# Beta folded in by mask products and TensorE broadcasts instead of a DRAM round trip, and a sum of squares accumulated in PSUM

**Trace summary.** The page is one execution under the profiler, slowest core; times in us unless marked ns, Lnnn a source line. Parts: engine busy times, 40 slices in busy tenths (PEclk is TensorE's granted clock), DMA queues, the critical chain, the costliest instruction groups (busy, mean ns, idle before and its releaser), DMA issues.

```text
span 1580.3 us, 34673 instructions
## 1 busy us (share of the span) xinstructions
PE 1568.6 (99%) x12667; PEld 1535.6 (97%) x12667; DVE 1162.4 (74%) x1920; ACT 888.7 (56%) x1396; POOL 64.1 (4%) x60
## 2 busy tenths in 40 slices
PE   9999999999999999999999999999999999999999
PEld 8989899999999998899999999999999999999999
DVE  7879877766569698777665668888756757688863
ACT  5565656555455665665554565666545456466653
POOL 3101001000000110010000000000010000100000
PEclk9999999999999999999999999999999999999999
DMA  6744254655646542457666546466565545656563
GB/s 197 218 150 121 68 160 148 199 169 170 184 142 180 154 138 81 134 161 219 197 189 187 176 137 182 152 200 185 181 186 184 167 136 161 190 156 200 183 189 120
DMA packets 274545, 262.79 MB, mean 166 GB/s; under 512 B 20537, under 2 KB 272869, under 8 KB 274451
## 3 DMA queue, kind: packets, MB, share of 16 engines
q1 hardware_dynamic: 272883, 257.49, 52.8%
q0 software_dynamic: 1376, 3.87, 0.9%
q10 hardware_dynamic: 192, 0.14, 0.0%
HBM read 256.70 MB, written 3.43 MB: 165 GB/s over the span
## 4 chain that ended last, share of the span: by engine, by line
PE 88%; DVE 8%; issue 2%; ACT 2%; DMA 0%; DVEq 0%; ACTq 0%
PE lin L557 24%; PE lin L560 24%; PE lin L565 23%; PE aux L923 6%; PE lin L923 3%; PE lin L611 3%; DVE wL L544 2%; PE lin L644 1%; PE lin L582 1%; DVE nT L2582 1%; DVE nL L2587 1%; PE aux L560 1%; PE aux L557 0%; PE aux L565 0%; DVE ML L2225 0%
## 5 line engine op out<-in xcount | busy, mean ns | idle before, releaser
L535 ACT ACTIVATE wH<-stage 128x1024 fp32r<-128x1024 f32 x488 | 493.5, 1049 | 459.5 <-PE lin L560 318.0
L544 DVE TENSOR_TENSOR wL<-stage,wH 128x1024 fp32r<-128x1024 f32 x488 | 571.8, 1215 | 127.5 <-PE lin L565 67.7
L557 PE MATMUL lin<-nH,wH 128*128 128x256 f32 (+2 forms) x2256 | 558.1, 286 | 0.8 <-DVE u L2631 0.6
L560 PE MATMUL lin<-nL,wH 128*128 128x256 f32 (+2 forms) x2256 | 553.3, 284 | 0.0
L557 PEld LDWEIGHTS lin<-nH,wH 128*128 128x128 f32 x2256 | 424.4, 188 | 4.2 <-issue 2.2
L560 PEld LDWEIGHTS lin<-nL,wH 128*128 128x128 f32 x2256 | 425.5, 189 | 0.9 <-issue 0.7
L565 PE MATMUL lin<-nH,wL 128*128 128x256 f32 (+2 forms) x2256 | 294.9, 283 | 0.0
L565 PEld LDWEIGHTS lin<-nH,wL 128*128 128x128 f32 x2256 | 281.5, 188 | 0.0
L557 PE MATMUL lin<-aH,wH 128*128 128x256 f32 (+1 forms) x704 | 172.4, 284 | 0.0
L560 PE MATMUL lin<-aL,wH 128*128 128x256 f32 (+1 forms) x704 | 172.2, 284 | 0.0
L560 PEld LDWEIGHTS lin<-aL,wH 128*128 128x128 f32 x704 | 132.8, 189 | 0.0
(11 more groups left out here) (421 smaller groups left out, 2151.5 us busy)
## 6 DMA issues: line engine op xcount, KB each, us to landing
stage<-in_w_up SPq DMA_DIRECT2D x88, 512.0 KB, 4.7
stage<-in_ffn_w_up SPq DMA_DIRECT2D x88, 512.0 KB, 4.5
stage<-in_w_in SPq DMA_DIRECT2D x52, 512.0 KB, 4.7
stage<-in_w_down SPq DMA_DIRECT2D x40, 512.0 KB, 3.7
stage<-in_ffn_w_down SPq DMA_DIRECT2D x40, 512.0 KB, 4.4
stage<-in_w_gate SPq DMA_DIRECT2D x32, 512.0 KB, 4.6
stage<-in_even_w_in SPq DMA_DIRECT2D x24, 512.0 KB, 4.6
stage<-in_w_out SPq DMA_DIRECT2D x16, 512.0 KB, 4.0
```

The source lines that it names most:

```text
L535: nc.scalar.activation(wH[:, s, ks, 0:n], stage[:, s, ks, 0:n], ACT.Copy).then_inc(sem["whi"], 1)
L544: nc.vector.tensor_tensor(wL[:, s, ks, 0:n], stage[:, s, ks, 0:n], wH[:, s, ks, 0:n].bitcast(F32), ALU.subtract).then_inc(sem["wlo"], 1)
L557: mm = nc.tensor.matmul(banks[b][0:rows_, 0:width], wH[:, s, k, cols], xh, start=start and n == 0, stop=False)
L560: mm = nc.tensor.matmul(banks[b][0:rows_, 0:width], wH[:, s, k, cols], xl, start=False, stop=False)
```

**Starting point.**

- median of 3 runs: 1580.92 us (1579.39 to 1582.13)
- profiled execution: its time, its span: 1582.13 us, 1580.3 us
- TensorE (PE) busy: 1568.6 us, 99%
- VectorE (DVE) busy: 1162.4 us, 74%
- ScalarE (ACT) busy: 888.7 us, 56%
- chain that ended last, by engine: PE 88%, DVE 8%, issue 2%, ACT 2%
- granted TensorE clock: 0.998

**Reference program.**

```python
beta = jax.nn.sigmoid(b.astype(f32))                      # one rate per token and head
m = jnp.where(strict, bc[..., None] * kk * decay, 0.0)
lhs = m + jnp.eye(CHUNK, dtype=f32)
rhs = jnp.concatenate([vc * bc[..., None], kc * (bc * jnp.exp(gcum))[..., None]], axis=-1)
sol = lax.linalg.triangular_solve(lhs, rhs, left_side=True, lower=True, unit_diagonal=True)
...
mu = jnp.mean(o, axis=-1, keepdims=True)                  # retention, 4 heads of 512
var = jnp.mean(jnp.square(o - mu), axis=-1, keepdims=True)
o = (o - mu) * lax.rsqrt(var + EPS) * gn_gain.astype(jnp.float32)
```

**Patch.** Beta is now taken from `ab`, where it lies by token, and stays there: ScalarE and VectorE make the sigmoid (`bt`, `beta`), and the DRAM tensors `logits`, their six DMAs per layer and the 68-row beta are gone. VectorE spreads beta over a diagonal (`bdiag`), a new product with ones per block (`bb0`, `bb1`, `bb2`) broadcasts it over the partitions, and `MT` is first beta times decay, then times the keys' product. The diagonal of `B` is ones, set once. The finished `A[b]` is multiplied by beta by token, and `new_values` waits for that. In the retention layer VectorE's four additions are gone, and the product with ones accumulates the four pieces of each head in PSUM.

```diff
-    + ["gb0", "gb1"] + ["kk0", "qk0", "kk1", "qk1"] + ["gb2", "kk2", "qk2"]
+    + ["gb0", "bb0", "gb1", "bb1"] + ["kk0", "qk0", "kk1", "qk1"] + ["gb2", "bb2", "kk2", "qk2"]
...
+        bdiag, free_at = blocks("bdiag", free_at)
...
-        beta, o = tile("beta", [SYSTEMS, META], o)
+        bt, o = tile("bt", [P, 3, 4], o)
+        beta, o = tile("beta", [P, 3, 4], o)
...
-                sp.wait_ge(sem["iab"], at("iab", l, 1))
-                for b in range(3):
-                    n = TB[b][1]
-                    sp.dma_start(bass.AP(logits[b], 0, [[n, 4], [1, n]]), iab[NARROW - 4:NARROW, tok(b)]).then_inc(sem["rates_out"], 16)
-                sp.wait_ge(sem["rates_out"], at("rates_out", l, 48))
-                for b in range(3):
-                    sp.dma_start(systems(beta, b), bass.AP(logits[b], 0, [[META, 4 * (TB[b][1] // META)], [1, META]])).then_inc(sem["rates_in"], 16)
...
                     n = TB[b][1]
-                    pe.wait_ge(sem["gt"], at("gt", l, 2 + b))
-                    mm(begin(f"gb{b}", l)[:, 0:4 * n], ones[0:n, :], gtri[b].rearrange("p h c -> p (h c)")).then_inc(filled(f"gb{b}"), 1)
+                    for name, src, count in ((f"gb{b}", gtri, 2 + 2 * b), (f"bb{b}", bdiag, 3 + 2 * b)):
+                        pe.wait_ge(sem["gt"], at("gt", l, count))
+                        mm(begin(name, l)[:, 0:4 * n], ones[0:n, :], src[b].rearrange("p h c -> p (h c)")).then_inc(filled(name), 1)
...
-                    pe.wait_ge(*(read(f"A{b}", l) if b else (sem["a_back"], at("a_back", l, 48))))
+                    pe.wait_ge(sem["ab_ready"], at("ab_ready", l, b + 1))
...
             for h in range(4):
-                pe.wait_ge(sem["osum"], h // 2 + 1)
-                mm(begin(f"ow{h}", L)[:, 0:SEQ], ones, sq16[:, 4 * h, :]).then_inc(filled(f"ow{h}"), 1)
+                pe.wait_ge(sem["osq"], h + 1)
+                ps = begin(f"ow{h}", L)
+                for e in range(4):
+                    t = mm(ps[:, 0:SEQ], ones, sq16[:, 4 * h + e, :], e == 0, e == 3)
+                t.then_inc(filled(f"ow{h}"), 1)
...
-                f(gl[:, :, :], gl[:, :, :], Ln, bias=one_col).then_inc(sem["sp_ln"], 1)
+                f(gl[:, :, :], gl[:, :, :], Ln, bias=one_col)
+                f(bt[:, :, :], ab[:, :, 12:16], Exp, scale=-1.0).then_inc(sem["sp_ln"], 1)
...
-                act.wait_ge(sem["rates_in"], at("rates_in", l, 48))
-                f(beta[:, :], beta[:, :], Exp, scale=-1.0).then_inc(sem["rates_exp"], 1)
...
+            v.memset(B.rearrange("p j c -> p (j c)")[:, 0:META * META:META + 1], 1.0)
...
+                own.done(v.tensor_scalar(bt[:, :, :], bt[:, :, :], 1.0, None, ALU.add))
+                own.wait()
+                v.reciprocal(beta[:, :, :], bt[:, :, :]).then_inc(sem["beta"], 1)
                 dve.wait_ge(sem["tables_in"], 32)
                 dve.wait_ge(sem["gt"], at("gt", l, 1))
+                dve.wait_ge(sem["beta"], at("beta", l, 1))
                 for b in range(3):
                     n = TB[b][1]
-                    v.tensor_tensor(gtri[b], bf(const("upto", n, n), 1, [n, 4, n]), bf(gg[0:n, b, :], 2, [n, 4, n]), ALU.mult).then_inc(sem["gt"], 1)
+                    for mask, src, spread in ((const("upto", n, n), gg, gtri), (ident[0:n, 0:n], beta, bdiag)):
+                        v.tensor_tensor(spread[b], bf(mask, 1, [n, 4, n]), bf(src[0:n, b, :], 2, [n, 4, n]), ALU.mult).then_inc(sem["gt"], 1)
...
                     own.done(v.tensor_tensor(decay[b], decay[b], bf(const("upto", n, n), 1, [n, 4, n]), ALU.mult))
+                    own.wait()
+                    dve.wait_ge(*full(f"bb{b}", l))
+                    v.tensor_tensor(MT[b], bank(f"bb{b}")[0:n, 0:4 * n].rearrange("p (h c) -> p h c", h=4), decay[b], ALU.mult).then_inc(emptied(f"bb{b}"), 1)
...
-                    own.wait()
-                    v.tensor_tensor(MT[b], bank(f"kk{b}")[0:n, 0:4 * n].rearrange("p (h c) -> p h c", h=4), decay[b], ALU.mult).then_inc(emptied(f"kk{b}"), 1)
+                    dve.wait_ge(*read(f"bb{b}", l))
+                    v.tensor_tensor(MT[b], bank(f"kk{b}")[0:n, 0:4 * n].rearrange("p (h c) -> p h c", h=4), MT[b], ALU.mult).then_inc(emptied(f"kk{b}"), 1)
...
-                    own.done(v.tensor_copy(B.rearrange("p j c -> p (j c)")[:, 0:META * META:META + 1], beta[:, :]))
-                    own.done(v.tensor_tensor(part[:, 0:META // 2], u, beta[:, 0:META:2], ALU.mult))
-                    own.wait()
-                    own.done(v.scalar_tensor_tensor(x, part[:, 0:META // 2], -1.0, beta[:, 1:META:2], ALU.mult, ALU.mult))
+                    own.done(v.tensor_scalar(x, u, -1.0, None, ALU.mult))
...
-                dve.wait_ge(sem["rates_exp"], at("rates_exp", l, 1))
-                own.done(v.tensor_scalar(beta[:, :], beta[:, :], 1.0, None, ALU.add))
-                own.wait()
-                own.done(v.reciprocal(beta[:, :], beta[:, :]))
...
+                dve.wait_ge(sem["a_back"], at("a_back", l, 48))
+                v.tensor_tensor(A[0], A[0], bf(beta[0:META, 0, :], 2, [META, 4, META]), ALU.mult).then_inc(sem["ab_ready"], 1)
...
                     v.tensor_tensor(x, x, bank(f"A{b}")[0:HALF, 0:4 * HALF].rearrange("p (h c) -> p h c", h=4), ALU.subtract).then_inc(emptied(f"A{b}"), 1)
+                    dve.wait_ge(*read(f"A{b}", l))
+                    v.tensor_tensor(A[b], A[b], bf(beta[:, b, :], 2, [P, 4, P]), ALU.mult).then_inc(sem["ab_ready"], 1)
...
-            split_lo(dve, M_O + O_G + 1, 0)
-            for two in range(2):
-                dve.wait_ge(sem["osq"], 2 * two + 2)
-                x = sq16[:, 8 * two:8 * two + 8, :].rearrange("p (h c) t -> p h c t", h=2)
-                own.done(v.tensor_tensor(x[:, :, 0:2, :], x[:, :, 0:2, :], x[:, :, 2:4, :], ALU.add))
-                own.wait()
-                v.tensor_tensor(x[:, :, 0, :], x[:, :, 0, :], x[:, :, 1, :], ALU.add).then_inc(sem["osum"], 1)
-            split_lo(dve, M_O + O_G + 1, 1)
+            for s in range(2):
+                split_lo(dve, M_O + O_G + 1, s)
```

More of the change, by code:

```diff
@@ L214 @@
     "conv": 12, "silu": 3, "sq_heads": 2, "sq_att": 1, "sq_ik": 1, "rn": 4, "qk_unit": 2, "att_unit": 3,
-    "sp_in": 1, "sp_ln": 1, "gt": 4, "eg": 4, "dec": 3, "kdx": 1, "qe": 1,
-    "rates_out": 3 * 16, "rates_in": 3 * 16, "rates_exp": 1, "rope_cos": 4, "rope_sin": 4, "swapped": 2 * 4 * 16, "rope": 4, "score": 6, "ml": 2 * len(UPPER), "mt_out": 3 * 16, "mt_in": 3 * 16, "solved": 1, "bt_out": 2 * 16, "b_out": 3 * 16, "x_back": 2 * 16, "a_back": 3 * 16,
+    "sp_in": 1, "sp_ln": 1, "gt": 7, "eg": 4, "dec": 3, "kdx": 1, "qe": 1,
+    "beta": 1, "rope_cos": 4, "rope_sin": 4, "swapped": 2 * 4 * 16, "rope": 4, "score": 6, "ml": 2 * len(UPPER), "mt_out": 3 * 16, "mt_in": 3 * 16, "solved": 1, "bt_out": 2 * 16, "b_out": 3 * 16, "x_back": 2 * 16, "a_back": 3 * 16, "ab_ready": 3,
     "nmx": 3, "soft": 2, "pn": 3, "ob_h": 3, "sqo": 3, "rno": 4, "oa": 4, "oa_h": 4, "oa_l": 4,
@@ L222 @@
 PER["act_own"] = 4
-PER["dve_own"] = 158
+PER["dve_own"] = 155
 SECOND = ("xh", "xl", "sqs", "xg", "xgs", "ufirst", "c2_in", "sq2", "rstd2", "n2", "nh2", "nl2", "raw2", "esq", "ern", "eunit", "enmx", "esoft", "epn", "eob_h", "egh", "econv",
-          "eb_h", "eb_l", "oraw", "orot", "osc", "osq", "osum", "ovar", "ogate", "og_h", "og_l", "tap2", "silu2", "conv2", "ah2", "al2")
+          "eb_h", "eb_l", "oraw", "orot", "osc", "osq", "ovar", "ogate", "og_h", "og_l", "tap2", "silu2", "conv2", "ah2", "al2")
 def bf(ap, axis, shape):
@@ L327, in build @@
         um = [nc.dram_tensor(f"um{b}", (4, TB[b][1] + 1, TB[b][1]), F32) for b in range(3)]
-        logits = [nc.dram_tensor(f"logits{b}", (4, TB[b][1]), F32) for b in range(3)]
         za = [nc.dram_tensor(f"za{b}", (4, TB[b][1] + 1, TB[b][1]), F32) for b in range(3)]
```

**Outcome.** Change in run time: +0.51%.

| | before | after |
|---|---|---|
| median of 5 runs | 1580.38 us | 1588.31 us (1587.5 to 1590.07) |
| ratio | | 1.0051, 95% interval 1.0036 to 1.0065 |
| profiled execution: its time, its span | 1582.13, 1580.3 us | 1586.76, 1585.0 us |
| PE, DVE, ACT busy | 1568.6, 1162.4, 888.7 us | 1572.1, 1166.2, 889.1 us |
| instructions of PE, DVE | 12667, 1920 | 12703, 1931 |

The direction was right; the loss is 7.9 us (5.7 to 10.3 by the interval) where 12.6 were forecast by the sum.

What follows compares the result with a forecast made beforehand. The prediction took TensorE to bound the kernel. Its terms, 5.7 for sums, -0.3 for additions, 4.8 for broadcasts and 2.4 for VectorE's delays, gave +12.6 us: 1593.5 us, 8 in 10 between 1590 and 1597.5.

Steps and rivals of the forecast that it cites:

- TensorE bounds the kernel: Whole kernel: TensorE is 99% busy and 88% of the chain, and the change gives it more work; slower 0.95.
- VectorE's additions: Retention layer: the four additions that go were off the chain and give back 0.3 us at most.
- the DRAM round trip of beta: Beta's path through DRAM: nobody on the chain waited for it, so its going gives nothing.
- the pricing of the delta rule: Both delta rules: 4.8 us for added broadcasts and 2.4 us for VectorE's work, 7.2 together.
- the broadcasts: Delta rules: three added products with ones cost 2.4 us per layer, 4.8 in all.
- VectorE's delays: Delta rules: VectorE's scaling of `A` on or near the chain costs 1.2 us per layer, 2.4 in all.
- The price of the sums: Retention layer: eight instructions become 32, at 0.2375 us each, so 24 more cost +5.7 us.
- the 0.3 us given back: Retention layer: the most that dropping VectorE's four additions returns, 0.3 us.
- The 0.2 us for scaling `A[0]`: Delta rule, 135 to 176 us, with VectorE on the chain: this scaling adds about 0.2 us.
- The scaling of `A[1]` and `A[2]`: Delta rule, just ahead of the weight split: some 1.3 us of VectorE work, delaying TensorE near 1 us more.

**Why the direction was right and the size was not.**

- That TensorE bounds the kernel and pays for every product added was right. Shown: with nothing changed but the sums of squares (twelve more products with ones, four VectorE additions less) the kernel took 1584.38 us instead of 1579.23. This is the main cause, 5.2 of the 7.9 us. In the trace 24 more instructions of 256 columns start 0.216 us apart, 24 x 0.216 = 5.2, and 0.2 us of waiting for VectorE goes.
- That VectorE's additions and the DRAM round trip of beta were off the chain was right for the additions: with them alone taken out of the kernel before, the time changed by a ratio of 0.9998 (0.9989 to 1.0008). 3.8 us of VectorE were traded for 5.2 us of TensorE in a stage where TensorE alone was the chain. The round trip was not tried by itself; the trace of the kernel before has no engine waiting for it: in layer 0 its loads were issued from 92.2 us on, and ScalarE and VectorE took their result up at 94.5 and 105.1 us.
- The step that failed is the pricing of the delta rule, where the prediction had 4.8 us for the broadcasts and 2.4 for VectorE's delays, 7.2 together. With the beta half of the change alone the kernel took 1582.10 us instead of 1579.23, +2.9 us (2.2 to 5.7 by the interval). Places in a trace are compared below by the start of each TensorE instruction against the start of the same one in the kernel before; so measured, the broadcasts cost 3.4 us and VectorE's delays 1.1 in the profiled execution of the kernel after. The next bullets take the terms one by one.
- The broadcasts were sized at 4.8 us and cost 3.4. The prediction took spans of merged rows, which hold the drain of the last product and short waits. The distance between starts is what a product takes from the next: 0.86 us for a product of 512 columns where 1.0 was used, about 0.3 for the small one where 0.42 was. The first two broadcasts also covered 0.2 us that TensorE had spent waiting for VectorE's `MT`.
- The price of the sums, 0.2375 us for each instruction from eight in 1.90 us, had the same flaw in small: with VectorE's additions gone and nothing else changed, the same eight took 1.73 us, 0.216 each, so 0.17 us of the 1.90 was waiting. With the 0.3 us given back, 5.4 us were forecast and 5.0 measured in the trace.
- The delays of VectorE were forecast at 1.2 us in each layer. The 0.2 us for scaling `A[0]` cost nothing: at 175 us TensorE's delay was that of the broadcasts and no more. The scaling of `A[1]` and `A[2]` cost 1.1 us in layer 0, as forecast: VectorE's weight split ended later and TensorE waited 0.85 us for it. With the scaling left out, that step was 0.0 us. In layer 1 the profiled execution shows no wait there: TensorE came to the same pass at 621.85 us, 0.06 us after the split had ended. It had run at half clock from 613.8 to 617.2 us, which is the likely reason why it came so late; no run shows that by itself. Of the 2.4 us forecast for VectorE's delays 1.1 are seen.
- The steps of the change in the profiled executions are 5.0 + 3.4 + 1.1 = 9.5 us, inside the interval of 5.7 to 10.3. The trace comes to 7.9 because TensorE lost 0.8 us less than before in a stretch at half clock in layer 1, a weight panel landed 0.9 us less late at 1016 us, and smaller differences, up and down, add up to 0.1. Neither of the two is a term of the prediction, which has no clock and no landing of weights in it, and no run shows that they are the change's. With the products with ones left out of beta's change, TensorE waited 0.9 us for the split in layer 1 too; with such a wait the parts would come to about 10.5 us, just above the interval.

The 0.8 us goes with the granted clock in 608 to 626 us. Columns of the rows are us, then busy time of PE, PEld, DVE, ACT and POOL with their counts, granted clock, DMA share, GB/s. First the kernel before:

```profile
608.00:626.00 18.00, 17.18 (x124) 15.78 (x123) 13.34 (x45) 9.59 (x21) 0.00 (x0) 0.81 0.20 65
```

Then the kernel after:

```profile
608.00:626.00 18.00, 17.04 (x132) 15.69 (x131) 15.51 (x51) 10.52 (x26) 0.00 (x0) 0.91 0.27 85
```

Beta's change without its scaling of `A[1]` and `A[2]`:

```profile
608.00:626.00 18.00, 16.98 (x138) 15.54 (x137) 15.27 (x46) 11.80 (x23) 0.00 (x0) 1.00 0.19 62
```

0.81 of 18 us is 6.8 us at the lower of the two levels (1.2 instead of 2.4 GHz), 0.91 is 3.4 us, 1.00 is none. From 605 to 632 us, the kernel after gained 0.8 us on the one before, and the kernel with no stretch at half clock 2.5. A stretch like this was also seen in layer 0, near 170 us, in both further executions with the old beta code (the sums alone, and the additions taken out), worth 0.9 and 1.0 us there, and in none of the five profiled executions with the new one. The kernel with the sums alone changed, 165 to 176 us:

```profile
165.00:176.00 11.00, 11.00 (x84) 10.18 (x84) 10.52 (x36) 8.40 (x18) 0.00 (x0) 0.84 0.02 8
```

Over both layers the old code spent 6.8, 10.2 and 6.8 us at half clock in three profiled executions, the new code 3.4, 6.8, 0, 3.4 and 0 in five.

Those are one execution of each kernel, and the other executions do not bear out that the new beta code has less of the half clock. The mean granted clock is on record for every execution; in the profiled ones 1.000 stands for no such stretch, 0.999 for 3.4 us, 0.998 for 6.8 and 0.997 for 10.2. Its average is 0.9983 for the kernel before (25 executions) and 0.9990 with the sums of squares alone changed (six), both with the old beta code; it is 0.9986 with beta alone changed (eight) and 0.9978 for the kernel after (six, timed apart from the others). Only where the new beta code lacked its scaling or its broadcasts was it higher, 0.9988 to 0.9992 (ten each). The kernel before took 1577.8 us on average at 1.000 (four executions) and 1580.3 at 0.997 (seven). By an estimate from these, the 0.0003 between the kernel before and beta alone is worth some 0.3 us, so the clock repays next to nothing of the change. At equal clock beta alone cost 3.8 us: 1583.1 against 1579.3 at 0.998, and 1582.4 against 1578.6 at 0.999. The steps of the beta half, 3.4 + 1.1 = 4.5 us, lie inside its interval of 2.2 to 5.7. What stays open is whether the scaling in layer 1 is usually paid for, and what makes the difference between 4.5 and 3.8 us.

The page "TensorE: Matmul & The Clock Gate" of the Trainium skill, in "Wait — 56ns, not 53.3ns?", gives the distance between starts, at the full clock, as N divided by 2.4 GHz plus about 2.5 ns. The page "FP8 and Floating Point Precision" of the Trainium skill, in "TensorE Precision Notes", counts four passes for true FP32. An estimate from the two pages, if each instruction of the pair makes two passes: 2 x 256 / 2.4 + 2.5 = 216 ns. The trace agrees, with 0.216 us. By that rule the twelve products would have been forecast at 5.2 us and not 5.7.

**What to carry to other kernels.**

Where one engine is the whole chain of a stage, an operation moved onto it costs its full time, and the work taken from another engine returns only the wait that engine caused: here 0.2 us for 3.8. Size an added instruction by the distance between starts of a back-to-back run of its kind, not by busy times or by rows that merge instructions. What one profiled execution of each kernel suggests of the clock, hold against the granted clock of all executions: here it did not stand. Where two engines are both nearly full, test each part of a change alone: here removing 1.7 us of TensorE's work uncovered 0.6 us of waiting for VectorE.

**What the runs showed of the hardware.**

- TensorE fell to half clock for 3.4 or 6.8 us in the middle of a kernel in which it is 99% busy, in some executions and not in others: near 610 us in six of the eight profiled, near 170 us in two. Around the place near 610 us lie small products of 64 and 128 columns and a wait of 0.8 us (0.9 in the kernel after) for VectorE's `S`. What sets it off was not found.
- The first 22 us of the kernel took 3.0 to 3.9 us more in one execution than in all seven others; the trace has its first record of the full clock at 17.8 us of the span there, and at 6.2 us in the kernel after, and between 8 and 18 us TensorE did 44 instructions in the one and 69 in the other; a pair of 128 columns on `zero` took 0.63 us in the one and 0.39 in the other. It is the profiled execution of the kernel before. In all seven others the first record of the full clock lies between 4.7 and 6.6 us. The page "TensorE: Matmul & The Clock Gate" of the Trainium skill says, in its part 1 on the clock gate, that the point of this rise varies from run to run by 500 ns either way; the traces here agree that it varies, but by far more, 4.7 to 17.8 us. A comparison of two single profiled executions, 1580.3 and 1585.0 us, would have understated the loss by 40%.
